# A decoder layer with a 32-expert mixture: bounds-checked gather and scatter of expert rows, and four raw buffers for the weight pieces

## The edit

Padding slots of `rows` are spread by 16384 per partition, so that they fall outside the bounds of both indirect DMAs, which now have a bounds check that drops such rows; only partition 0 keeps an index in bounds. The token index keeps the high bits. The two gather tiles are set to zero by VectorE at the start of the experts part, and the first gather waits for that. The raw buffers become four, the fourth in the last 2048 words ahead of R7, and each of the six pieces of an expert has a semaphore of its own.

```diff
@@ -29,6 +29,7 @@
 SLOTS = 2 * S + NE * P
 NB = SLOTS // P
 NBT = NB + 4
+FAR = 16384
 EPS = 1e-6
 BIG = 1.0e30
 
@@ -374,9 +375,12 @@
             sp.wait_ge(s_sq2, NT)
             sp.wait_ge(s_vg, 2 * NT)
             for j in range(NPC):
+                if j == RAW - 1:
+                    sp.wait_ge(s_hn, NT)
+                    sp.wait_ge(s_lg, NT)
                 if j >= RAW:
                     sp.wait_ge(region.s_pL, j + 1 - RAW)
-                region.load_piece(sp, weights, 0, j)
+                region.load_piece(sp, weights, 0, j, 0)
 
         @block.gpsimd
         def _(pool):
@@ -423,7 +427,7 @@
 
                     nc.gpsimd.iota(tid, pattern=[[S // 2, 2], [1, TAU], [S, 2]], base=1, channel_multiplier=TAU).then_inc(s_tri, 1)
                     nc.gpsimd.iota(pi, pattern=[[1, 1]], base=0, channel_multiplier=1).then_inc(s_tri, 1)
-                    nc.gpsimd.iota(zi, pattern=[[P, NBT]], base=2 * S + 1, channel_multiplier=1).then_inc(s_tri, 1)
+                    nc.gpsimd.iota(zi, pattern=[[P, NBT]], base=2 * S + 1, channel_multiplier=FAR).then_inc(s_tri, 1)
 
                     for b in range(4):
                         nc.gpsimd.iota(spread[:, EG * b:EG * b + EG], pattern=[[4, 2], [8, 2], [16, 2]],
@@ -433,7 +437,7 @@
             for j in range(EARLY):
                 pool.wait_ge(region.s_pH, j + 1)
                 at = slice(2 * PC * j, 2 * PC * j + PC)
-                nc.gpsimd.tensor_tensor(out=region.wL[:, at], in0=region.raw[j % RAW], in1=region.wH[:, at].bitcast(F32),
+                nc.gpsimd.tensor_tensor(out=region.wL[:, at], in0=region.raw_piece(j), in1=region.wH[:, at].bitcast(F32),
                                         op=ALU.subtract).then_inc(region.s_pL, 1)
 
         @block.scalar
@@ -582,8 +586,8 @@
             nc.scalar.activation(rt_x, rt_x, ACT.Exp).then_inc(s_re, 1)
 
             for j in range(EARLY):
-                act.wait_ge(region.s_raw[j % RAW], 32 * (j // RAW + 1))
-                nc.scalar.activation(region.wH[:, 2 * PC * j:2 * PC * j + PC], region.raw[j % RAW],
+                act.wait_ge(region.s_raw[j], 32)
+                nc.scalar.activation(region.wH[:, 2 * PC * j:2 * PC * j + PC], region.raw_piece(j),
                                      ACT.Copy).then_inc(region.s_pH, 1)
 
         @block.vector
@@ -1219,8 +1223,9 @@
 ARENA = _end
 
 
-RAW, RING, NPC, PC = 3, 8, 6, 2048
+RAW, RING, NPC, PC = 4, 8, 6, 2048
 EARLY = 4
+RAW_AT = AT["R7"][1] - RAW * PC
 HP = 6
 
 
@@ -1235,12 +1240,12 @@
         self.nc, self.base = nc, base
 
 
-        assert AT["R7"][1] - AT["R7"][0] == RAW * PC
-        self.raw = [self.own(f"raw{j}", AT["R7"][0] + PC * j, PC, F32) for j in range(RAW)]
+        assert AT["R7"][1] - AT["R7"][0] == (RAW - 1) * PC
+        self.raw = self.own("raw", RAW_AT, RAW * PC, F32)
         split = self.own("split", 0, 2 * RING * PC, F32R)
         self.wH, self.wL = split, split[:, PC:]
         sem = lambda name: ctx.enter_context(nc.semaphore(name))
-        self.s_raw = [sem(f"piece_loaded{j}") for j in range(RAW)]
+        self.s_raw = [sem(f"piece_loaded{j}") for j in range(NPC)]
         self.s_pH = sem("pieces_high")
         self.s_pL = sem("pieces_split")
         self.s_h = [sem(f"h_loaded{j}") for j in range(NT)]
@@ -1252,19 +1257,24 @@
 
         return self.nc.alloc_sbuf_tensor_at(name, [P, n], dt, offset=self.base + 4 * at)[:, :]
 
-    def load_piece(self, sp, weights, e, j):
+    def raw_piece(self, n):
+
+        at = ((n + 1) % RAW) * PC
+        return self.raw[:, at:at + PC] if isinstance(at, int) else self.raw[:, bass.ds(at, PC)]
+
+    def load_piece(self, sp, weights, e, j, place):
 
         w1, w3, w2 = weights
         row = bass.ds(e, 1)
-        dst = self.raw[j % RAW].rearrange("p (k n) -> p k n", k=2)
+        dst = self.raw_piece(NPC * place + j).rearrange("p (k n) -> p k n", k=2)
         for half in range(2):
             if j < 4:
                 src = (w1, w3)[half].rearrange("e (k p) f -> p e k f", p=P)[:, row, 2 * j:2 * j + 2, :]
                 sp.dma_start(dst[:, :, FF * half:FF * half + FF],
-                             src.rearrange("p e k f -> p (e k) f")).then_inc(self.s_raw[j % RAW], 16)
+                             src.rearrange("p e k f -> p (e k) f")).then_inc(self.s_raw[j], 16)
             else:
                 src = w2.rearrange("e (k p) f -> p e k f", p=P)[:, row, 2 * (j - 4) + half, :]
-                sp.dma_start(dst[:, half, :], src.rearrange("p e f -> p (e f)")).then_inc(self.s_raw[j % RAW], 16)
+                sp.dma_start(dst[:, half, :], src.rearrange("p e f -> p (e f)")).then_inc(self.s_raw[j], 16)
 
 
 def h_tile(region, i):
@@ -1291,14 +1301,14 @@
         def sem(name):
             return ctx.enter_context(nc.semaphore(name))
 
-        raw, wH, wL = region.raw, region.wH, region.wL
+        wH, wL = region.wH, region.wL
         free = [2 * RING * PC]
 
         def part(name, n, dt=F32):
 
             at = free[0]
             free[0] += n
-            assert free[0] <= AT["R7"][0]
+            assert free[0] <= RAW_AT
             return region.own(name, at, n, dt)
 
         xg = [part(f"xg{j}", D) for j in range(2)]
@@ -1356,7 +1366,7 @@
                 e = word(sp, i + (NBT + 2), NE - 1)
                 for j in range(NPC):
                     sp.wait_ge(s_pL, NPC * i + (NPC + j + 1 - RAW))
-                    region.load_piece(sp, weights, e, j)
+                    region.load_piece(sp, weights, e, j, i + 1)
 
 
             assert D * (NT - HP) <= 3 * 2 * PC and (NPC * NE) % RING == 0
@@ -1378,8 +1388,8 @@
                 pool.wait_ge(s_idx, x + 1)
                 nc.gpsimd.tensor_tensor(out=after[:, :], in0=ident[0:1, 0:1], in1=ident[0:1, 0:1], op=ALU.add)
                 pool.indirect_dma_start(out=xg[j][:, :], out_offset=None, in_=hn_d,
-                                        in_offset=bass.IndirectOffsetOnAxis(ap=idx[j][:, :], axis=0)
-                                        ).then_inc(s_xg[j], 16)
+                                        in_offset=bass.IndirectOffsetOnAxis(ap=idx[j][:, :], axis=0),
+                                        bounds_check=S - 1, oob_is_err=False).then_inc(s_xg[j], 16)
 
             def scatter(y, j):
 
@@ -1389,9 +1399,10 @@
                 pool.wait_ge(s_odx, y + 1)
                 nc.gpsimd.tensor_tensor(out=after[:, :], in0=ident[0:1, 0:1], in1=ident[0:1, 0:1], op=ALU.add)
                 pool.indirect_dma_start(out=y_d, out_offset=bass.IndirectOffsetOnAxis(ap=odx[j][:, :], axis=0),
-                                        in_=yo[j][:, :], in_offset=None).then_inc(s_ys[j], 16)
-
-            pool.wait_ge(s_tok, 1)
+                                        in_=yo[j][:, :], in_offset=None,
+                                        bounds_check=2 * S + P * NBT - 1, oob_is_err=False).then_inc(s_ys[j], 16)
+
+            pool.wait_ge(s_tok, 4)
             gather(0, 0, False)
             gather(1, 1, False)
             last = last_block(pool)
@@ -1416,10 +1427,10 @@
         def _(act):
             def high(e, j):
 
-                act.wait_ge(s_raw[j % RAW], 32 * (2 * e + j // RAW + 1))
+                act.wait_ge(s_raw[j], 32 * e + 32)
                 slot = 2 * ((NPC * e + j) % RING)
                 out = wH[:, bass.ds(slot * PC, PC)] if not isinstance(slot, int) else wH[:, slot * PC:slot * PC + PC]
-                nc.scalar.activation(out, raw[j % RAW][:, :], ACT.Copy).then_inc(s_pH, 1)
+                nc.scalar.activation(out, region.raw_piece(NPC * e + j), ACT.Copy).then_inc(s_pH, 1)
 
             def rows_high(x, j, half, later):
                 act.wait_ge(s_xt, 2 * x + half + 1)
@@ -1517,7 +1528,7 @@
                 dve.wait_ge(s_pH, NPC * e + j + 1)
                 slot = 2 * ((NPC * e + j) % RING)
                 at = bass.ds(slot * PC, PC) if not isinstance(slot, int) else slice(slot * PC, slot * PC + PC)
-                sub(wL[:, at], raw[j % RAW][:, :], wH[:, at]).then_inc(s_pL, 1)
+                sub(wL[:, at], region.raw_piece(NPC * e + j), wH[:, at]).then_inc(s_pL, 1)
 
             def rows_low(x, j, half):
                 dve.wait_ge(s_xH, 2 * x + half + 1)
@@ -1538,7 +1549,11 @@
                 dve.wait_ge(s_ys[j], 16 * (y // 2))
                 nc.vector.tensor_copy(yo[j][:, BK:D], YB[:, BK:2 * BK]).then_inc(s_yV, 1)
 
-            nc.vector.tensor_scalar(token[:, :], rows[:, :], S - 1, None, ALU.bitwise_and).then_inc(s_tok, 1)
+            for j in range(2):
+                nc.vector.memset(xg[j][:, :], 0.0).then_inc(s_tok, 1)
+            nc.vector.tensor_scalar(token[:, :], rows[:, :], 0x7FFFFFFF - S, None, ALU.bitwise_and).then_inc(s_tok, 1)
+            dve.wait_ge(s_tok, 3)
+            nc.vector.tensor_scalar(token[0:1, :], rows[0:1, :], S - 1, None, ALU.bitwise_and).then_inc(s_tok, 1)
 
             for j in range(EARLY, NPC):
                 low(0, j)
```

## The program it belongs to

```python
D_MODEL, SEQ, N_EXPERTS, EXPERT_TOPK, EXPERT_FF, ROW_BLOCK = 1024, 2048, 32, 2, 512, 128

def hier_moe(h, w_group, w_expert, w1, w3, w2):
    ...
    padded = ((counts + ROW_BLOCK - 1) // ROW_BLOCK) * ROW_BLOCK
    ...
    row_token = jnp.zeros((cap,), jnp.int32).at[dest].set((order // EXPERT_TOPK).astype(jnp.int32))
    row_gate = jnp.zeros((cap,), f32).at[dest].set(gates[order])
    ...
    def expert_block(args):
        xb, e = args
        return (jax.nn.silu(xb @ w1[e]) * (xb @ w3[e])) @ w2[e]

    yr = lax.map(expert_block, (xr, blk_e)).reshape(cap, d)
    out = jnp.zeros((n, d), f32).at[row_token].add(yr.astype(f32) * row_gate[:, None])
```

## Where the time went without the edit

| | |
|---|---|
| median of 3 runs | 2075.74 us (2072.57 to 2077.84) |
| profiled execution, its own time | 2077.42 us |
| its span in the profile | 2075.7 us |
| mean granted TensorE clock | 0.934 |
| busy: TensorE, VectorE, ScalarE, GpSimd | 85%, 53%, 35%, 14% |
| bytes moved by DMA | 373.98 MB, of which the indirect queue 49.97 MB |
| scatters of the experts part (copies of `rows` to `odx`, L1388) | 46 |
| piece splits (L1422), mean of one | 188, 1917 ns |

### Its profile

How to read it: one execution, slowest core, us unless ns; L and a number is a source line. 1 busy time by engine, 2 the same in 40 slices (tenths; PEclk the granted TensorE clock), 3 DMA queues, 4 the chain that set the end, 5 groups by cost and what they waited for, 6 DMA issues and landing times. The chain is left out here.

```text
span 2075.7 us, 28446 instructions
## 1 busy us (share of the span) xinstructions
PE 1756.8 (85%) x7608; PEld 1203.5 (58%) x7609; DVE 1105.8 (53%) x1451; ACT 718.9 (35%) x804; POOL 290.0 (14%) x409
## 2 busy tenths in 40 slices
PE   6984998879999789999249999999999999999810
PEld 3444644744554555455137777777778777777700
DVE  5933786146556101111656666666666666667638
ACT  3231332211111111111215555555545555555512
POOL 2100010000000000000311121222112222122115
PEclk9997999999999899999559999999999999999955
DMA  8118303531101411101317778888776777788787
GB/s 243 31 68 169 103 21 123 171 145 61 61 31 61 149 55 61 61 32 50 142 65 267 252 277 283 293 283 289 273 267 243 264 280 271 268 301 290 255 330 318
DMA packets 152374, 373.98 MB, mean 180 GB/s; under 512 B 20864, under 2 KB 29136, under 8 KB 151280
## 3 DMA queue, kind: packets, MB, share of 16 engines
q1 hardware_dynamic: 136000, 314.38, 44.4%
q0 software_dynamic: 13872, 49.97, 6.5%
q10 hardware_dynamic: 2448, 8.91, 1.1%
HBM read 308.99 MB, written 64.23 MB: 180 GB/s over the span
## 5 line engine op out<-in xcount | busy, mean ns | idle before, releaser
L1514 DVE TENSOR_TENSOR split<-raw,split 128x2048 f32 (+1 forms) x188 | 430.6, 2292 | 240.2 <-ACT split L1422 233.5
L1422 ACT ACTIVATE split<-raw 128x2048 f32 (+1 forms) x188 | 360.2, 1917 | 282.9 <-DMA raw<-in_moe_w 152.5
L1140 PE MATMUL UP<-arena 128*128 128x512 f32 x1024 | 449.1, 597 | 9.6 <-issue 8.5
L1140 PEld LDWEIGHTS UP<-arena 128*128 128x128 f32 x1024 | 194.1, 192 | 241.6 <-issue 240.2
L1621 PE MATMUL H<-split,xH 128*128 x736 | 300.7, 409 | 17.5 <-DVE split L1514 15.3
L1623 PE MATMUL H<-split,xL 128*128 x736 | 291.1, 396 | 0.0
L1622 PE MATMUL H<-split,xH 128*128 x736 | 290.3, 394 | 0.0
L991 PE MATMUL UP<-arena 128*128 128x512 f32 x512 | 224.1, 597 | 0.0
L816 DVE SCALAR_TENSOR_TENSOR arena<-arena,UP 128x512 f32<-128x512 f32 x32 | 22.0, 688 | 328.6 <-ACT arena L538 326.9
L1621 PEld LDWEIGHTS H<-split,xH 128*128 128x128 f32 x736 | 139.9, 190 | 52.4 <-issue 26.9
L991 PEld LDWEIGHTS UP<-arena 128*128 128x128 f32 x512 | 97.2, 192 | 116.2 <-issue 116.2
(11 more groups left out here) (272 smaller groups left out, 1925.6 us busy)
## 6 DMA issues: line engine op xcount, KB each, us to landing
raw<-in_moe_w SPq DMA_DIRECT2D x384, 512.0 KB, 4.9
arena<-in_x SPq DMA_DIRECT2D x32, 512.0 KB, 4.3
arena<-y_d SPq DMA_DIRECT2D x32, 512.0 KB, 18.5
arena<-W_d SPq DMA_DIRECT2D x16, 512.0 KB, 3.4
arena<-in_ssm_w_out SPq DMA_DIRECT2D x2, 4096.0 KB, 13.5
arena<-T_d SPq DMA_DIRECT2D x16, 512.0 KB, 3.8
arena<-G_d SPq DMA_DIRECT2D x32, 256.0 KB, 4.1
h_d<-arena SPq DMA_DIRECT2D x16, 512.0 KB, 2.9
```

The lines of the kernel that those rows point to most:

```text
L1140: last = nc.tensor.matmul(UP[nh][:, BK * vg:BK * vg + BK], hT[i % 2][:, P * k:P * k + P], w[:, D * vg + BK * nh:D * vg + BK * nh + BK], st ...
L1422: nc.scalar.activation(out, raw[j % RAW][:, :], ACT.Copy).then_inc(s_pH, 1)
L1514: sub = lambda out, a, h: nc.vector.tensor_tensor(out=out, in0=a, in1=h.bitcast(F32), op=ALU.subtract)
```

## Expected

TensorE was taken to set the pace of the experts part, with late weights behind its waits. 2076 - 20 + 3 = 2059, with a little allowed for other waits 2060 us; 8 times in 10 between 2042 and 2075.

## Timing with the edit

The edit saved 1.5% of the run time.

The changed kernel takes 2044.3 us as the median of four runs (2040.38 to 2046.76), against 2074.24 us before: a ratio of 0.9853, 95% interval 0.9829 to 0.9876, so 1.5% or about 30 us faster. The prediction was 2060 us; the measured time lies within its range, but the gain is about twice what was forecast.

The account below looks back on a forecast made before the run.

Parts of the forecast that it names:

- TensorE's 41.3 us of waits among the blocks are late weights: Experts part, 1120 to 1960 us: TensorE's three waits, 20.9 + 14.6 + 5.8 us, all read as late weights; at most about 41 us.
- Half of it is won, about 20 us: Experts part: fourth buffer and less traffic win half of 41.3 us; DMA engines, 79% busy, are near full at one-block experts.
- Skipping 30% of the gathered and scattered rows helps the supply: Indirect queue, experts part: 5888 slots for 4096 real rows; skipping padding takes 30% of its 14.4% DMA time, 4.4%.
- The two clears and the extra operation cost about 3 us at the start: Before the first gather: clears cost up to 2.8 us, with the extra operation about 3 us, all on the path.
- The last scatter may give back one microsecond: End of the experts part: fewer rows in the last scatter may give back one us.
- The way to the other side: Experts part: ScalarE's order and bytes bind, nothing won; gathers 0.2 us late per block, 2086 us; slower by over 0.3%: 0.08.

## Looking back

### Why the prediction went the right way and half the distance

The main cause of the measured gain is the fourth raw buffer. With it alone the kernel took 2032.68 us against 2073.61 us before (ratio 0.9803), and TensorE went from its first transposes to its last product in 852.6 us in place of 893.2. With the skipped padding alone it took 2071.51 us (ratio 0.9989), with the separate semaphores alone 2073.68 us against 2077.8 us (ratio 0.9993). The whole change, at 2044.3 us, is some 12 us slower than its best part (10.0 us by the profiled spans), since the padding part costs about 9 us between ScalarE's first split and TensorE's first transposes, and wins nothing once the fourth buffer is there: that stretch of the blocks takes 853.1 us with it, 852.6 us without.

Point by point:

- *TensorE's 41.3 us of waits among the blocks are late weights, also those on the SiLU, since the SiLU stands behind splits in ScalarE's order.* Right. ScalarE's waits for pieces fell from 151.3 us to 11.5 us, and the 20.9 us of waits by way of the SiLU went with them but for 1.4 us; 8.8 us of TensorE's waits are left, 2.8 of them in the last block.
- *Half of it is won, about 20 us, because the DMA engines are near full at one-block experts, where a fourth buffer can't bring pieces sooner.* This is the step that failed. The term was 40 us, not 20. An average of 79% busy, with full stretches in it, was read as a limit of bytes. With the fourth buffer alone the share among the blocks was 79% for 78%, but the engines moved 289 GB/s in place of 275, and 396 GB/s in place of 349 in their fullest 20 us. Transfers were late because a buffer came free late: the landing of its two DMAs (4.9 us from issue, the median of one), ScalarE's split (1.9 us) and VectorE's split (2.3 us) follow each other before the next load into that buffer can start. Of 810 us in the kernel before, the queue that issues the loads stood waiting for VectorE's splits for 600. As an estimate from these figures, that is 9.1 us or more a buffer, so three buffers bring a piece every 3.0 us at best and four every 2.3 us. TensorE was busy for 843.6 us over 46 blocks, 18.3 us each, so an expert with one block uses up its six pieces at one per 3.1 us: three buffers leave nothing to spare. Of the 40.1 us, 34.6 are idle time of TensorE (49.6 us before, 15.0 us after). The other 5.5 us are the same 3871 matmuls taking less time, which fits the clock: three of the eight 80 to 100 us stretches from 1120 to 1900 us had a granted clock of 0.98 before, and all of them 1.00 after, so a little of TensorE's work ran at the lower of its two levels (1.2 and 2.4 GHz). No run separates the two.
- *Skipping 30% of the gathered and scattered rows helps the supply.* The bytes did go (31% less on the indirect queue over the span, 34.26 MB for 49.97), but only with three buffers did that shorten the blocks, by 4.8 us in the profiled execution, and the start took it back. With three buffers and nearly all gathered rows dropped the kernel took 2053.78 us, and each DMA of a piece landed in 4.4 us in place of 4.9, which fits a loop that fewer bytes shorten; that run worked on zeros as well, so it does not show this by itself. With a fourth buffer the bytes made no difference.
- *The two clears and the extra operation cost about 3 us at the start.* Mis-sized: the start grew by 8.9 us. The clears were in fact cheaper than bounded, 0.91 us each, and brought 2.3 us. But the delay put GpSimd's index copy under VectorE's splits, and it took 4.39 us in place of 0.18. With VectorE held back until the gather was issued, the start was 4.2 us shorter. Some 0.5 us is the issue of the bounds-checked DMA, and about 1.9 us a gather that lands later, 6.5 us after its issue in place of 4.65, with the weight pieces now issued ahead of it; whether those delay it was not isolated. The Trainium skill, SBUF — State Buffer, section "Who interferes with whom", says that a VectorE instruction with two inputs in SBUF contends with a GpSimd instruction that reads SBUF. The Trainium skill, SBUF — State Buffer, section "Summary: rules for kernel authors", says of the two that the one issued second blocks until the first is done. The trace agrees for the copy that it is blocked: 4.39 us beside two splits of together 4.47 us, to the end of the second and not of the first, and 0.18 us without them. The Trainium skill, SBUF — State Buffer, section "Who interferes with whom", also infers that such an operation of VectorE does not hold up GpSimd's making of DMA descriptors. That the runs don't bear out for this indirect DMA, which also reads its indices from SBUF: with VectorE held back for one copy only, its issue took 3.03 us beside a split, and 1.19 us when undisturbed.
- *The last scatter may give back one microsecond.* No: from the last product to the end it took 97.5 us before and 97.4 us after.
- *The way to the other side: bounds-checked DMAs make each gather 0.2 us late, 9 us over 46 blocks, and 2086 us in all* (2076 + 9 + 3 is 2088). GpSimd's gap ahead of a gather did grow, 20.9 us over 44 of them with the check and 8.6 us over 42 without, both with four buffers: 0.3 us each. But TensorE did not wait for it: the blocks took 853.1 us with the check and 852.6 us without.

The two errors have opposite signs, 20 us too little won and 6 us too little lost, so the time stayed within the range while the forecast gain was half of what was measured. That is luck in part: had the start cost the 3 us of the forecast, the time would have been some 2038 us, below the range.

### What to carry to other kernels

When a busy engine waits for streamed data and the DMA engines are busy for 80% of the time, follow one buffer round its loop (landing, each reader, release) and set it against the rate that is needed, before bytes are called the limit; here the busy share was 78% when weights were late and 79% when they were not. A change in two parts should be timed in parts: here one gave 41 us and the other took back about 12. And a small operation put ahead of another engine's work costs more than its own length if it moves that work under a long instruction it can't run beside.

### What the runs showed of the hardware

- A row dropped by the bounds check still leaves a packet. The kernel has 152374 packets before and after, but those under 512 bytes rose from 20864 to 24702, by 3838. That is the number of dropped rows: 1792 padding rows in the gathers and as many in the scatters of 46 blocks, and 127 in each of two gathers past the last block. The bytes fell by 15.7 MB, which is 3838 rows of 4 KB. The page's DMA line of the changed kernel:

```profile
DMA packets 152374, 358.27 MB, mean 176 GB/s; under 512 B 24702, under 2 KB 32974, under 8 KB 151280
```

- The bounds check costs GpSimd about 0.3 us per indirect DMA ahead of the instruction: with the check 23.7 us of gaps in 44 scatters, without it 8.9 us in 45 (total, times, longest). Among the blocks it was off the path. First the changed kernel, then the one with the raw buffers alone:

```profile
POOL y_d L1401 <- issue: 23.7, 44, 0.6
```

```profile
POOL y_d L1401 <- issue: 8.9, 45, 0.3
```

- With the fourth buffer VectorE's splits fall together with GpSimd's index copies (one word per partition) more often. One such copy took 2.22 us, issued 0.11 us after a split of 2.29 us, and 0.18 us with none beside it. The mean of a copy rises from 671 to 1373 ns in the kernel with the raw buffers alone, and from 806 to 1502 ns for the scatter's. TensorE does not see it. The pages' rows of before and of that kernel:

```profile
L1376 POOL COPY idx<-token 128x1 int32 (+1 forms) x48 | 32.2, 671 | 393.5 <-PE XB L1617 349.0
```

```profile
L1386 POOL COPY idx<-token 128x1 int32 (+1 forms) x48 | 65.9, 1373 | 371.8 <-PE XB L1627 327.3
```
